# A product-key decoder layer: one routing of queries, and its selection, moved behind the attention units

**Trace summary.** One profiled execution on the slowest core, in us unless ns is written; L12 is line 12 of the kernel. 1 busy time (PEld: TensorE's weight loads), 2 busy tenths in 40 slices (PEclk: granted clock), 3 DMA queues, 4 the chain that ended last, 5 costly groups with the idle time before them and its releaser, 6 DMA issues.

```text
span 1763.9 us, 27490 instructions
## 1 busy us (share of the span) xinstructions
PE 1681.8 (95%) x10039; PEld 1499.1 (85%) x10039; DVE 1369.9 (78%) x3052; ACT 693.9 (39%) x1039; POOL 726.8 (41%) x510
## 2 busy tenths in 40 slices
PE   7999998989988999999999999999999999999998
PEld 6778776555655679989999999999999999999998
DVE  5474955757678778999999960995798888888886
ACT  5334235241322323436435643564343333333332
POOL 5243430000000466777786777778462222222220
PEclk9999998999899999999999999999999999999999
DMA  4122213535353787879997999899999999999993
GB/s 164 43 96 74 94 48 120 179 108 190 105 179 101 256 314 226 265 241 334 316 344 255 318 360 369 313 339 351 380 385 342 343 333 344 334 344 331 339 336 119
DMA packets 158791, 442.46 MB, mean 251 GB/s; under 512 B 15824, under 2 KB 50256, under 8 KB 155360
## 3 DMA queue, kind: packets, MB, share of 16 engines
q1 hardware_dynamic: 117040, 290.04, 47.1%
q0 software_dynamic: 41472, 151.01, 23.6%
q10 hardware_dynamic: 176, 0.07, 0.0%
HBM read 399.12 MB, written 41.94 MB: 250 GB/s over the span
## 4 chain that ended last, share of the span: by engine, by line
PE 59%; DVE 17%; DMA 3%; ACT 2%; issue 2%; POOL 1%; DVEq 0%; ACTq 0%
PE psum L2191 29%; PE psum L1238 6%; PE psum L1308 4%; PE psum L1309 4%; PE psum L1310 4%; PE psum L1225 3%; DMA u<-in_u 3%; PE psum L1337 2%; DVE hits L1875 2%; PE psum L1138 2%; DVE hits L1872 1%; DVE rows_sb L1792 1%; DVE hot L1961 1%; DVE pick L1876 1%; DVE psum L1841 1%
## 5 line engine op out<-in xcount | busy, mean ns | idle before, releaser
L1589 POOL TENSOR_TENSOR ul<-u,uh 128x1024 fp32r<-128x1024 f32 x128 | 317.8, 2487 | 389.5 <-ACT uh L1497 388.1
L1308 PE MATMUL psum<-split,uh 128*128 128x368 f32 x1024 | 350.0, 342 | 11.9 <-POOL ul L1589 10.2
L2191 PE MATMUL psum<-wh,vl 128*128 128x368 f32 x1024 | 338.7, 331 | 0.0
L1309 PE MATMUL psum<-split,uh 128*128 128x368 f32 x1024 | 338.0, 330 | 0.0
L1310 PE MATMUL psum<-split,ul 128*128 128x368 f32 x1024 | 337.8, 330 | 0.0
L2164 POOL DMA_INDIRECT v_row<-in_v,tri x128 | 147.3, 1150 | 335.8 <-DVE mixed L2263 328.2
L1308 PEld LDWEIGHTS psum<-split,uh 128*128 128x128 f32 x1024 | 193.5, 189 | 16.3 <-POOL ul L1589 12.6
L1309 PEld LDWEIGHTS psum<-split,uh 128*128 128x128 f32 x1024 | 193.8, 189 | 1.4 <-issue 1.4
L1310 PEld LDWEIGHTS psum<-split,ul 128*128 128x128 f32 x1024 | 193.3, 189 | 0.0
L2191 PEld LDWEIGHTS psum<-wh,vl 128*128 128x128 f32 x1024 | 192.3, 188 | 0.0
L1497 ACT CAST uh<-u 128x1024 fp32r<-128x1024 f32 x128 | 133.8, 1047 | 123.7 <-DMA u<-in_u 123.5
(11 more groups left out here) (341 smaller groups left out, 3289.1 us busy)
## 6 DMA issues: line engine op xcount, KB each, us to landing
u<-in_u SPq DMA_DIRECT2D x128, 512.0 KB, 5.7
v<-in_v SPq DMA_DIRECT2D x64, 1024.0 KB, 5.0
act_mat<-act_w SPq DMA_DIRECT2D x128, 184.0 KB, 5.8
w<-act_mat SPq DMA_DIRECT2D x64, 368.0 KB, 7.3
wraw<-in_w_wide SPq DMA_DIRECT2D x18, 1024.0 KB, 5.2
w_low<-in_w_branch_b SPq DMA_DIRECT2D x8, 1024.0 KB, 5.3
w_high<-in_w_branch_a SPq DMA_DIRECT2D x8, 1024.0 KB, 5.4
w_low<-in_w_out SPq DMA_DIRECT2D x8, 1024.0 KB, 5.3
```

The source lines that it names most:

```text
L1308: nc.tensor.matmul(out, high[:, c], dense_x[0][:, c], start=(c == 0), stop=False)
L1309: nc.tensor.matmul(out, high[:, c], dense_x[1][:, c], start=False, stop=False)
L1589: nc.gpsimd.tensor_tensor(ul[:, n % U_COLS], u[:, n % U_COLS], uh[:, n % UH_COLS].bitcast(F32), ALU.subtract).then_inc(s["u_low"], 1)
L2191: mm = nc.tensor.matmul(bank(m, c)[:, 0:WIDTH], lhs, rhs, start=first and k == 0 and p == 0, stop=final and p == 2)
```

**Starting point.**

- time, median of 3 runs: 1768.29 us (1765.66 to 1772.87)
- profiled execution: 1765.66 us, span 1763.9 us
- TensorE matmul: busy 1681.8 us (95%)
- VectorE: busy 1369.9 us (78%)
- ScalarE: busy 693.9 us (39%)
- GpSimd: busy 726.8 us (41%)
- chain that ended last: TensorE 59%, VectorE 17%, DMA 3%, ScalarE 2%, waiting for nothing shown 2%
- mean granted TensorE clock: 0.983 of full speed

**Reference program.**

```python
def peer_ffn(xn, w_query, sub_keys, u, v):
    def one_block(xb):                                   # 128 tokens
        q = (xb @ w_query).reshape(BLOCK, PEER_HEADS, 2, PEER_HALF)
        s = jnp.einsum('thcd,hckd->thck', q, sub_keys)   # two scores per head over 128 keys
        s1, i1 = lax.top_k(s[:, :, 0], PEER_TOPK)        # 16 of each
        s2, i2 = lax.top_k(s[:, :, 1], PEER_TOPK)
        cand_s = s1[..., :, None] + s2[..., None, :]     # 256 sums, flattened
        cand_i = i1[..., :, None] * N_KEYS + i2[..., None, :]
        top_s, top_c = lax.top_k(cand_s, PEER_TOPK)
        expert = jnp.take_along_axis(cand_i, top_c, axis=-1)
        g = jax.nn.softmax(top_s, axis=-1)
        ue, ve = jnp.take(u, expert, axis=0), jnp.take(v, expert, axis=0)
        act = jax.nn.gelu(jnp.einsum('thkd,td->thk', ue, xb), approximate=False)
        return jnp.einsum('thk,thkd->td', g * act, ve)
```

**Modification.** The first selection's parts are spread over steps 36 to 52 (they took 36 to 48). The second routing is made at step 50, both halves in one interleaved call into banks 0 to 3, where its halves had steps 45 and 46 and shared banks with the projections; its scores are copied at step 51 and its selection takes steps 52 to 63 (it took 48 to 62). The spreading of the extra rows, their gathers and their GELU come later, with the tables for them made in `extra_rows`, behind the packing. One pair of columns moves from ahead of the second gate stage to ahead of the first, and routing 3 comes two pairs of columns earlier.

```diff
--- before.py
+++ after.py
@@ -848,21 +848,20 @@
 W_SLOTS = 4
 
 ROUTE = [0, 1, GATHERED, 2]
-SCORE_FIRST, SCORE_SECOND = (33, 45), (34, 46)
-FIND_AT = ((36, 37, 38, 39, 40), (48, 49, 50, 51, 52))
-PAIR_AT = (41, 53)
-BEST_AT = ((41, 41, 42, 42, 43), (53, 53, 54, 54, 54))
-PICK_AT = ((43, 44, 45, 47), (55, 55, 61, 61))
-SETTLE_AT = (48, 62)
-
-EXTRA_TABLES_STEP = NT * UNITS - 2
-EXTRA_SPREAD_STEP = NT * UNITS + 1
-EXTRA_KNOWN_STEP = NT * UNITS + 3
-EXTRA_ACT_STEP = NT * UNITS + 15
+SCORE_FIRST, SCORE_FIRST_REST, SCORE_SECOND = 33, 34, NT * UNITS + 2
+FIND_AT = ((36, 37, 40, 41, 43), (52, 53, 54, 55, 56))
+PAIR_AT = (44, 57)
+BEST_AT = ((44, 47, 48, 48, 48), (58, 58, 59, 59, 60))
+PICK_AT = ((49, 49, 50, 51), (61, 61, 62, 62))
+SETTLE_AT = (52, 63)
+
+EXTRA_SPREAD_STEP = NT * UNITS + 5
+EXTRA_KNOWN_STEP = NT * UNITS + 6
 EXTRA_DOTS_BEFORE = {NT * UNITS + 8: 4, NT * UNITS + 9: 4}
 EXTRA_DOTS_BEHIND = {NT * UNITS + 13: 4, NT * UNITS + 14: 4}
-EXTRA_GATHERS_AT = {3: 4, 6: 4, 7: 4, 11: 4, 12: 4, 15: 2, 17: 2, 19: 2, 21: 2, 23: 2, 25: 2}
+EXTRA_GATHERS_AT = {4: 4, 6: 4, 7: 4, 11: 4, 12: 2, 13: 2}
 EXTRA_MIXES_AT = (2, 2, 2, 2, 2, 2, 2, 2)
+EXTRA_GATHERS_AT |= {18: 2, 20: 2, 22: 2, 24: 2, 26: 2, 28: 2}
 assert sum(EXTRA_DOTS_BEFORE.values()) + sum(EXTRA_DOTS_BEHIND.values()) == sum(EXTRA_MIXES_AT) == EXTRA
 assert sum(EXTRA_GATHERS_AT.values()) == 2 * EXTRA
 
@@ -878,7 +877,7 @@
 STORES = 8
 
 TAIL_COLUMNS = LAST_STEP - FIRST_COLUMN + 1
-AHEAD = (0, 17, 10, 9)
+AHEAD = (0, 18, 9, 9)
 STARTS = [0]
 for _i in range(1, NT):
     STARTS.append(STARTS[-1] + AHEAD[_i] + TURN_PAIRS[_i])
@@ -887,7 +886,7 @@
 TAIL_AT = TURNS_AT[DENSE] + TURN_PAIRS[DENSE]
 PAIRS = N_KEYS // 2
 FIRST_PAIR = TAIL_COLUMNS // 2
-assert TAIL_COLUMNS % 2 == 0 and FIRST_PAIR + 8 < TURNS_AT[1]
+assert TAIL_COLUMNS % 2 == 0 and FIRST_PAIR + 7 < TURNS_AT[1]
 assert TAIL_AT < PAIRS and AHEAD[2] > STORES and AHEAD[3] > STORES
 
 U_COLS = 4
@@ -1257,8 +1256,8 @@
                         half = int(j == OUT_RIGHT)
                         half_product(W_PIECES * t + 4 + 2 * half, mixedT, half)
                     elif j == TURN_HN:
-                        if 1 <= t <= 2:
-                            pe.wait_ge(s["s_out"], 2 * t)
+                        if t == 1:
+                            pe.wait_ge(s["s_out"], 2)
                         pe.wait_ge(s["hn_ready"], t + 1)
                         turn_row(s["hn_turned"])
                     elif j in (QUERY_LEFT, QUERY_RIGHT):
@@ -1342,7 +1341,7 @@
             def spread_extra():
 
                 pe.wait_ge(s["extra_ready"], 1)
-                pe.wait_ge(s["scores_used"], len(PLAN))
+                pe.wait_ge(s["s_out"], 4)
                 to = extra_spread[:].rearrange("p g t -> p (g t)")
                 for half in range(2):
                     nc.tensor.matmul(extra_hn[:, half * 512:(half + 1) * 512], to, extra_row[:, half * 512:(half + 1) * 512],
@@ -1374,24 +1373,27 @@
                 beside(step)
                 if (NT - 1) * UNITS + 2 <= step < NT * UNITS + 2:
                     turn_last_meta(*ALL_UNITS[step - 2][1:])
-                for r in range(2):
-                    if step == SCORE_FIRST[r]:
-                        pe.wait_ge(s["keys_loaded"], 16)
-                        pe.wait_ge(s["streamed"], 2 * (r + 2))
-                        route(r, 0, SIDE)
-                    if step == SCORE_SECOND[r]:
-                        pe.wait_ge(s["s_out"], 2 * r + 1)
-                        route(r, 1, SIDE)
+                if step == SCORE_FIRST:
+                    pe.wait_ge(s["keys_loaded"], 16)
+                    pe.wait_ge(s["streamed"], 4)
+                    route(0, 0, SIDE)
+                if step == SCORE_FIRST_REST:
+                    pe.wait_ge(s["s_out"], 1)
+                    route(0, 1, SIDE)
+                if step == SCORE_SECOND:
+                    pe.wait_ge(s["scores_used"], len(PLAN))
+                    pe.wait_ge(s["pT_ready"], len(ALL_UNITS))
+                    route_halves(1, 0, 2)
                 if step == EXTRA_SPREAD_STEP:
                     spread_extra()
                 if step >= FIRST_COLUMN:
                     column(step - FIRST_COLUMN)
             pe.wait_ge(s["extra_known"], 1)
             route_halves(2, 2, SIDE)
-            alone(FIRST_PAIR, FIRST_PAIR + 6)
+            alone(FIRST_PAIR, FIRST_PAIR + 4)
             pe.wait_ge(s["s_out"], 6)
             route_halves(3, 2, SIDE)
-            alone(FIRST_PAIR + 6, TURNS_AT[1])
+            alone(FIRST_PAIR + 4, TURNS_AT[1])
             pe.wait_ge(s["s_out"], 8)
             sum_extra()
             for i in range(1, NT):
@@ -1526,11 +1528,10 @@
                 early = (NT - 1) * UNITS + 2 <= step < len(ALL_UNITS) + 2
                 if 2 <= step < len(ALL_UNITS) + 2:
                     turn_out(*ALL_UNITS[step - 2])
-                for r in range(2):
-                    if step == SCORE_FIRST[r] + 1:
-                        score_out(r, 0, SIDE)
-                    if step == SCORE_SECOND[r] + 1:
-                        score_out(r, 1, SIDE)
+                if step == SCORE_FIRST + 1:
+                    score_out(0, 0, SIDE)
+                if step == SCORE_FIRST_REST + 1:
+                    score_out(0, 1, SIDE)
                 mixed_out(step)
                 roots = phase_of(step, NT - 2) == ROOTS
                 if early:
@@ -1547,23 +1548,27 @@
                 if step < len(ALL_UNITS):
                     for key in scores_beside(*ALL_UNITS[step]):
                         use_score(*key)
-                for r in range(2):
-                    if step == BEST_AT[r][-1] + 1:
-                        exps(r)
+                if step == BEST_AT[0][-1] + 1:
+                    exps(0)
                 if step == len(ALL_UNITS) + 1:
                     for n in range(UH_COLS):
                         u_high(n)
+                if step == SCORE_SECOND + 1:
+                    score_out(1, 0, 0)
+                    score_out(1, 1, 2)
                 if step > FIRST_COLUMN:
                     column(step - 1 - FIRST_COLUMN)
-                if step == EXTRA_ACT_STEP:
-                    act.wait_ge(s["extra_used"], EXTRA)
-                    nc.scalar.activation(extra_dots[:], extra_dots[:], ACT.Gelu).then_inc(s["extra_act"], 1)
+                if step == BEST_AT[1][-1] + 1:
+                    exps(1)
             score_out(2, 0, 2)
             score_out(2, 1, SIDE)
-            alone(FIRST_PAIR, FIRST_PAIR + 6)
+            alone(FIRST_PAIR, FIRST_PAIR + 1)
+            act.wait_ge(s["extra_used"], EXTRA)
+            nc.scalar.activation(extra_dots[:], extra_dots[:], ACT.Gelu).then_inc(s["extra_act"], 1)
+            alone(FIRST_PAIR + 1, FIRST_PAIR + 4)
             score_out(3, 0, 2)
             score_out(3, 1, SIDE)
-            alone(FIRST_PAIR + 6, TURNS_AT[1] - 2)
+            alone(FIRST_PAIR + 4, TURNS_AT[1] - 2)
             exps(2)
             alone(TURNS_AT[1] - 2, TURNS_AT[1])
             gates(1)
@@ -1792,21 +1797,18 @@
                 nc.vector.scalar_tensor_tensor(ring[k % U_RING], ring[k % U_RING], 1.0, hn0, ALU.mult, ALU.mult,
                                                accum_out=dots[:, k:k + 1]).then_inc(s["dotted"], 1)
 
-            def extra_tables():
-
+            def extra_rows(weight):
+
+                dve.wait_ge(s["outs_turned"], 2 * DENSE)
+                dve.wait_ge(s["gain_loaded"], 16)
+                packed = extra_pack[:].rearrange("p a g t -> p a (g t)")
+                nc.vector.tensor_copy(packed[:, 0], pick[:].rearrange("p h k -> p (h k)"))
+                nc.vector.tensor_copy(packed[:, 1], weight)
                 by_group = m.ident[:].rearrange("p (g t) -> p g t", g=EXTRA_GROUPS)
                 nc.vector.tensor_copy(extra_spread[:], bcast(m.ident[:, P - EXTRA:], 1, EXTRA_GROUPS))
                 nc.vector.memset(extra_gather[:, 0:P - EXTRA], 0.0)
                 nc.vector.tensor_reduce(extra_gather[:, P - EXTRA:], by_group.rearrange("p g t -> p t g"), X, ALU.add)
                 nc.vector.tensor_reduce(extra_mask[:], by_group, X, ALU.add)
-
-            def extra_rows(weight):
-
-                dve.wait_ge(s["outs_turned"], 2 * DENSE)
-                dve.wait_ge(s["gain_loaded"], 16)
-                packed = extra_pack[:].rearrange("p a g t -> p a (g t)")
-                nc.vector.tensor_copy(packed[:, 0], pick[:].rearrange("p h k -> p (h k)"))
-                nc.vector.tensor_copy(packed[:, 1], weight)
                 nc.vector.scalar_tensor_tensor(extra_row[:], m.stream[:, 0, :], inv[:, 0:1], gain_row[:],
                                                ALU.mult, ALU.mult).then_inc(s["extra_ready"], 1)
                 dve.wait_ge(s["extra_ready"], 1)
@@ -1978,8 +1980,6 @@
                 for _ in range(EXTRA_DOTS_BEHIND.get(step, 0)):
                     extra_dot(extra_dotted)
                     extra_dotted += 1
-                if step == EXTRA_TABLES_STEP:
```

(6 more changed lines are left out.)

**Outcome.** Change in run time: +0.61%.

The changed kernel took 1781.28 us (median of 8 runs, 1777.37 to 1790.68), the kernel before, beside it, 1771.17 us. The ratio is 1.0061, with a 95% interval from 1.0037 to 1.0087: slower by 10.1 us between the two medians, or 10.8 us by the ratio. The profiled execution of the changed kernel took 1781.83 us, with a span of 1780.0 us.

The account below looks back on a forecast made before the run. TensorE and VectorE were taken to set the pace in turn, VectorE from 684 to 937 us. Of TensorE's gain of about 12 us, about 6 reach the end, giving 1762 us, range 1752 to 1774.

Parts of the forecast that it names:

- TensorE gains about 12 us in front: Before the first column: removed or shorter waits, faster matmuls and 2 us from paired routing give TensorE about 12 us.
- the 1.6 us wait for a score copy: TensorE's wait ahead of the first column, claimed to be removed entirely, 1.6 us.
- the wait for headT: TensorE's 3.7 us wait, claimed to vanish because a pick-out step of the first selection no longer stands in front.
- the slow matmuls behind it: The 16 query-product matmuls after headT, claimed to lose about 2.8 us, from 9.88 to about 7.1 us.
- the longest wait for ul: TensorE's wait of 4.0 us, whose GpSimd queue also holds single-row gathers, claimed to lose 2 us.
- VectorE's work is only moved, some 20 us of it: An estimated 20 us of the first selection go from before 555 us into the stretch behind it.
- VectorE will end the second selection some 6 us earlier: Behind 555 us, with 31 of 129 us free for the moved work, VectorE finishes the second selection about 6 us earlier.
- Saturated VectorE keeps its length behind 684 us: From 684 to 937 us VectorE, busy 248.56 of 253 us, sets the pace and its stretch stays as long.
- The pairs of columns sum to zero: One more pair ahead of the first gate stage fills TensorE's time; one fewer ahead of the second removes as much.
- The strongest way to the other side: The compressed VectorE stretch overflows, later gathers and pick-outs end 8 us later, everything behind follows, 1776 us; slower had chance 0.2.

**Why the prediction was wrong.**

**Forecast: 1762 us, 6 us below the 1768.3 us known of the kernel before; measured 1781.3 us against 1771.2.** The sum missed in sign. The steps one by one:

**TensorE gains about 12 us in front: right in kind, too large in size.** Two terms came as forecast: the 1.6 us wait for a score copy went, and the second routing took 2.06 us for both halves, where each half had taken about that. Three came short: the wait for headT fell from 3.7 to 1.3 us and did not vanish, the slow matmuls behind it took 8.76 instead of 9.88 us (granted clock 0.81 instead of 0.72) where 7.1 were hoped for, and the longest wait for ul did not shrink (4.6 us, before 4.0). And new waits stand beside them, 2.2 us for a turned row and, behind the first column, 4.0 us for `gates_last`. The first column started only about 4 us earlier: at 575.2, 577.8 and 584.1 us in three traces with the changed front, at 581.6 to 585.5 us in four with the old one.

**VectorE's work is only moved, some 20 us of it: right in size for the two stretches it was read from.** Between 450 and 555 us VectorE was busy 62.1 us instead of 82.3, between 555 and 684 us 118.1 instead of 98.0. Some of it is dearer at its new place: an elementwise product of two SBUF tensors (`hits`, 128x1600) took 1.82 us while GpSimd was idle and up to 3.9 us beside its column work, while the reduction of the same size took 1.82 us everywhere. The Trainium skill, SBUF — State Buffer, "Who interferes with whom", says that a VectorE instruction with two SBUF inputs contends with a GpSimd instruction that reads SBUF, and that a reduction does not on trn2; the trace agrees.

**VectorE will end the second selection some 6 us earlier: wrong, and the first step that failed.** I read 31 us of idle time in 129 us as room for 20 us of work. VectorE started the third selection at 697.1 us instead of 683.6 us, 13.5 us later. Counted from the first column to there, it was not 20 but 33.3 us of work that came in (112.7 us busy, before 79.4), as the second selection, too, now begins behind the first column (its search at 590.3 us, before at 562.5), and of 22.5 us of idle time 9.2 stayed. The first selection's work is only a part of it: without its pick-outs the third selection started at 686.9 us, but with the whole selection back at its old steps it still started at 699.6 us, as VectorE then stood idle for TensorE's products and had its four last pick-outs still to do behind them. Nor does this work cost the kernel more at its new place: leaving the pick-outs out gained 0.28% in the changed kernel and 0.32% in the kernel before.

**The largest part of the loss that a run could name was not in the prediction at all.** The change also asks for the fourth routing and its score copy two pairs of columns earlier. I named that edit in the description and gave it no price. The copy overwrites scores that VectorE is still searching; ScalarE waited 7.9 us for it, with the GELU and the high parts of the next columns behind it in its queue. TensorE stood 2.9 us, GpSimd 8.8 us, the gathers behind GpSimd's column work went out late, and VectorE waited 7.3 us for their rows. That is the main cause of the measured outcome as far as it was found: with only this routing put back the ratio to the kernel before fell from 1.0061 [1.0037, 1.0087] to 1.0025 [1.0006, 1.0044], and the waits for the search, for the GELU and for the rows were gone. The size is less sure than the cause, as these intervals overlap a little and the medians alone give 0.57% and 0.37%.

**It costs only since VectorE comes late.** In the kernel before, the same move by two pairs left the time where it was (ratio 0.9990 [0.9970, 1.0011]; ScalarE waited 0.6 us), and a move by four pairs, which brings the copy ahead of the end of the search there too, made a wait of 13.8 us and a ratio of 1.0037 [1.0017, 1.0057]. So this part of the loss comes of two edits together: VectorE's search ends later, and its result is asked for earlier. The request alone was free. Lateness alone was not tested at this size: with the last parts of the second selection late in the kernel before, VectorE was only 2.8 us later, and the ratio was 1.0012 [0.9994, 1.0030].

**"Saturated VectorE keeps its length behind 684 us": wrong.** It was a chain with VectorE in it, not VectorE alone. From 684 to 937 us VectorE was busy 7.4 us less than before, and waited instead, for rows whose gathers had been held by a wait two engines away. TensorE's waits in this stretch also cost clock: from 794 to 801 us, behind a wait of 4.6 us for the packed picks (`twin`), the granted clock was 0.50, the 1.2 GHz level. From the first column to the final product TensorE stood 13.1 us longer than before and was busy 8.9 us longer.

**The pairs of columns sum to zero: right.** With them put back the changed kernel took 1779.0 us, a ratio of 1.0059 [1.0039, 1.0079].

**The strongest way to the other side named the direction, and missed the size.** It had gathers and pick-outs ending 8 us late and 1776 us. VectorE was 13.5 us late at the third selection, and 19.2 us at `twin`. I gave this way a chance of 0.2; the forecast rested on an idle share, and such a share does not say when an engine may work.

**What stays open:** the 0.25% that the changed kernel keeps with the fourth routing back. Its trace still has TensorE waiting 5.2 us for ul, behind a gather that waits for the late VectorE, and `twin` 207.1 us behind the first column instead of 192.3, while TensorE has one more pair of columns, about 8 us, to do ahead of it. Which edit makes VectorE late was not isolated: the second selection's place and the later extra gathers were not put back alone in the changed kernel (the attempt with both selections early held GpSimd for 13.2 us, and took 1784.7 us). The later gathers alone were not tried.

**What to carry to other kernels.**

When a change delays a producer and, in the same edit, advances the consumer's request, price the meeting of the two first: write down when the result is ready and when it is asked for, and see which queue stands behind the request. Undoing a wait of 8 us on an engine that is 39% busy gained 0.36% here (0.20% by the medians), and making one of 13.8 us in the kernel before cost 0.37%, because the columns and the gathers were queued behind it. Idle time in a stretch is room for more work only where the work is ready and nothing that others wait for stands behind it.

**What the runs showed of the hardware that I had not expected.**

Small VectorE instructions, too, can take long beside GpSimd's column work: a cast of 128x128 that takes 0.23 us at its shortest took 5.3 us once in the changed kernel (`top_at_f`, from 751.0 us on, while GpSimd made two `ul` from 751.4 to 756.2 us), and the comparison of 128x1600 (`hits`) 1.82 us at its shortest and 5.4 us at its longest (7.8 us with the first selection put back to its old steps). The medians of that comparison were 1.82 us in the kernel before and 2.05 us in the changed one. Moving such work from a stretch where GpSimd is idle to one where it is busy made it dearer for VectorE: the four pick-outs of the first selection took 22 us before and 25.5 us after.
